# A limit on how many weight tiles are under way in the DMA queue, from tile 100 on

**Trace summary.** One profiled execution on the slowest core, in us unless ns is written; L12 is line 12 of the kernel. 1 busy time (PEld: TensorE's weight loads), 2 busy tenths in 40 slices (PEclk: granted clock), 3 DMA queues, 4 the chain that ended last, 5 costly groups with the idle time before them and its releaser, 6 DMA issues.

```text
span 688.2 us, 8372 instructions; the slowest of 8 cores (684.7 to 688.2 us)
## 1 busy us (share of the span) xinstructions
PE 631.5 (92%) x3081; PEld 406.5 (59%) x3081; DVE 592.4 (86%) x787; ACT 523.7 (76%) x674; POOL 1.0 (0%) x8
## 2 busy tenths in 40 slices
PE   4999999999999999999999998889979898888974
PEld 2456598569796655555557565445546555545641
DVE  3779955997899999899999998888888888979897
ACT  4689756776778877698979887777777777777783
POOL 0000000000000000000000000000000000000000
PEclk9999999999999999999999999999999999999998
DMA  8999999999899999999999999999999999999970
GB/s 270 332 343 341 345 330 339 343 343 344 291 330 340 341 336 346 332 344 347 334 346 331 344 342 339 345 334 342 332 349 345 340 333 339 347 341 344 330 249 35
DMA packets 31965, 225.03 MB, mean 327 GB/s; under 512 B 3559, under 2 KB 3687, under 8 KB 4979
## 3 DMA queue, kind: packets, MB, share of 16 engines
q1 hardware_dynamic: 31832, 223.93, 95.9%
q10 hardware_dynamic: 93, 0.57, 0.3%
HBM read 223.97 MB, written 0.52 MB: 326 GB/s over the span
## 4 chain that ended last, share of the span: by engine, by line
DMA 41%; PE 36%; DVE 13%; ACT 6%; issue 3%; SPq 0%; ACTq 0%; DVEq 0%
DMA raw<-w_all 41%; PE ps L1071 34%; DVE w_lo L618 7%; ACT w_hi L363 3%; DVE ff L834 2%; DVE raw_lo L618 2%; ACT staged L381 1%; PE ps L1096 1%; ACT qg_hi L387 0%; ACT probs L408 0%; ACT hid_tok L483 0%; DVE least L678 0%; ACT w_lo L363 0%; PE ps L1143 0%; DVE y_lo L751 0%
## 5 line engine op out<-in xcount | busy, mean ns | idle before, releaser
L618 DVE TENSOR_TENSOR w_lo<-raw,w_hi 128x1024 fp32r<-128x1024 f32 x394 | 465.0, 1219 | 68.3 <-ACT w_hi L363 65.9
L363 ACT ACTIVATE w_hi<-raw 128x1024 fp32r<-128x1024 f32 x408 | 419.5, 1058 | 118.1 <-DMA raw<-w_all 73.9
L1071 PE MATMUL ps<-w_hi,x_hi 128*66 128x512 f32 x342 | 137.0, 401 | 0.7 <-issue 0.3
L1071 PE MATMUL ps<-w_hi,x_lo 128*66 128x512 f32 x342 | 135.9, 398 | 0.0
L1071 PE MATMUL ps<-w_lo,x_hi 128*66 128x512 f32 x342 | 109.4, 399 | 3.2 <-DVE w_lo L618 2.9
L1071 PE MATMUL ps<-w_hi,ext_hi 128*68 128x512 f32 x160 | 64.5, 403 | 10.0 <-ACT w_hi L363 9.9
L1071 PEld LDWEIGHTS ps<-w_lo,x_hi 128*66 128x66 f32 x342 | 46.3, 138 | 39.2 <-DVE w_lo L618 8.8
L1071 PEld LDWEIGHTS ps<-w_hi,x_hi 128*66 128x66 f32 x342 | 47.3, 139 | 34.3 <-issue 3.4
L1071 PEld LDWEIGHTS ps<-w_hi,x_lo 128*66 128x66 f32 x342 | 47.4, 139 | 31.1 <-issue 1.4
L1071 PE MATMUL ps<-w_hi,ext_lo 128*68 128x512 f32 x160 | 63.8, 399 | 0.0
L1071 PE MATMUL ps<-w_lo,h_t 128*128 128x512 f32 x154 | 54.3, 435 | 1.9 <-DVE w_lo L618 0.7
(11 more groups left out here) (184 smaller groups left out, 660.1 us busy)
## 6 DMA issues: line engine op xcount, KB each, us to landing
raw<-w_all SPq DMA_DIRECT2D x202, 1024.0 KB, 32.3
raw<-x_scores SPq DMA_DIRECT2D x4, 1024.0 KB, 28.6
raw<-x_sums SPq DMA_DIRECT2D x4, 1024.0 KB, 21.1
raw<-w_all SPq DMA_DIRECT2D x2, 512.0 KB, 7.9
raw<-w_all SPq DMA_DIRECT2D x4, 256.0 KB, 24.7
ext_raw<-x_ext_t SPq DMA_DIRECT2D x1, 544.0 KB, 3.6
z<-x_tok ACTq DMA_DIRECT2D x1, 528.0 KB
out<-z SPq DMA_DIRECT2D x2, 256.0 KB, 2.0
```

The source lines that it names most:

```text
L363: act.activation(high_part(i), raw[SLOT[n]][:, HW * (i % 2):HW * (i % 2) + HW], ACT.Copy).then_inc(half_hi, 1)
L618: dve.tensor_tensor(low_part(i), raw[SLOT[n]][:, HW * (i % 2):HW * (i % 2) + HW], high_part(i).bitcast(F32), ALU.subtract).then_inc(half_l ...
L1071: return pe.matmul(dst, left, right, start=start, stop=stop)
```

**Starting point.**

| | before |
|---|---|
| time, median of 2 runs | 690.79 us (690.65 to 690.93) |
| the profiled execution: its time, its span | 690.16 us, 688.2 us |
| spans of the 8 cores | 684.7 to 688.2 us |
| busy share of TensorE, VectorE, ScalarE | 92%, 86%, 76% |
| busy share of the 16 DMA engines in the weights' queue | 95.9% |
| read from HBM by this core | 223.97 MB, 326 GB/s over the span |
| the chain that ended last, by engine | DMA 41%, TensorE 36%, VectorE 13%, ScalarE 6% |
| SyncE waits for a slot (VectorE's count) | 485.2 us in 182 waits |

**Task.**

```python
def reference(x, ...):                              # x: (1, 512, 2048)
    mix = hybrid_mixer(x, w_in, b_gates, w_sc_conv, mh_gain, w_out)
    x = layer_norm(alpha * x + mix, ln1_g, ln1_b)   # alpha = 2 ** 0.25
    ff = conv_ffn(x, w_up, w_ffn_conv, b_ffn_conv, w_down)
    return layer_norm(alpha * x + ff, ln2_g, ln2_b)

def hybrid_mixer(x, w_in, ...):
    proj = einsum('bsd,dn->bsn', x, w_in)           # n = 3*1024 + 4*1024 + 8
    # short gated convolution y = B * conv3(C * h) on 1024 columns,
    # mLSTM with 4 heads of 256 on the other 1024
    return einsum('bsd,de->bse', concatenate([y_conv, y_mlstm]), w_out)

def conv_ffn(x, w_up, w_ffn_conv, b_ffn_conv, w_down):
    hid = causal_dwconv(einsum('bsd,df->bsf', x, w_up), w_ffn_conv, b_ffn_conv)
    val, gate = hid[..., :5632], hid[..., 5632:]
    return einsum('bsf,fd->bsd', silu(gate) * val, w_down)
```

**Patch.** Ahead of the load of tile n, SyncE also waits until tile n-4 (n from 100 to 129), n-3 (130 to 179) or n-2 (180 to 211) has landed from all DMA engines. Each tile's load adds 16 to its slot's semaphore; `USES` is how many tiles went to that slot before, so that the count below is that tile's own. Nothing else is changed: the same loads, slots, order and arithmetic.

```diff
 WHOLE = (211,)
+
+UNDER_WAY = ((100, 4), (130, 3), (180, 2))
+
+
+def ahead(n):
+
+    return next((count for first, count in reversed(UNDER_WAY) if n >= first), None)
...
                 if BEFORE[n] is not None:
                     sp.wait_ge(half_lo, 2 * BEFORE[n] + 2)
+                if ahead(n) is not None:
+                    landed = n - ahead(n)
+                    sp.wait_ge(raw_in[SLOT[landed]], 16 * USES[landed])
                 if n == 0:
```

**Forecast.** The prediction took the arrival of weights through busy DMA engines as the bound, the end hanging on the slowest of 16. 690.8 - 3 regained + 0.5 lost to gaps = 688.3 us, 8 times in 10 between 683 and 694.

**Effect.** New time over old: 1.0106, so slower.

The changed kernel is slower by about one per cent: 699.64 us (median of 11 runs) beside 691.92 us for the kernel before (10 runs). The ratio is 1.0106, with a 95% interval of 1.0084 to 1.0128, or 7.3 us on 691.9. The forecast was 688.3 us and its range ended at 694.

A forecast was written before the change was run, and what follows sets the result against it.

The forecast's parts named there:

- What bounds the end: Last third: arrival of weights bounds the kernel, a 1,024 KB tile every 3.05 us at 344 GB/s, DMA engines always busy.
- The gain from keeping the engines together: Tiles 180 to 211: engines ahead are held back, laggards partly catch up; 3 of 6 us regained and carried to the end.
- 6 us of lead: Tiles 180 to 211: what the engines ahead give up, about 6% of the 98 us these tiles take.
- the lag of 6 to 8 us: Near the end, after 660 us: estimated distance of the slowest DMA engine behind the mean one.
- The catching up: With half the engines idle, the rate per busy share rose from 344 to 359 GB/s, 4%, so laggards partly catch up.
- The loss from gaps: With two tiles under way: the slowest engine's 3.05 us of work covers an issue of about 2.0 us; 0.5 us lost.
- the sum: Whole kernel: 690.8 us less 3 us regained plus 0.5 us lost to gaps, 688.3 us.
- The way to the other side: Last 32 tiles: the lagging engine changes, waits leave others dry, 0.3 us a tile, about 700 us; no chance of its own.
- Slower by over 2%: Whole kernel: the outcome of a time more than 2% longer than before, given a chance of 0.06.

**Why the prediction was wrong.**

**What bounds the end: right.** It said that the arrival of weights bounds the last third, a tile every 3.05 us with all DMA engines busy, and that the end hangs on the slowest of the 16. Before, DMA moved 342 GB/s from 600 to 640 us with a busy share of 1.00; after, a loss of arrival went through to the end nearly in full (7.0 us at tile 210, 7.3 us in the time).

**The gain from keeping the engines together: right in mechanism, and its size was met elsewhere.** The engines that are ahead are held back, and 3 of their 6 us of lead were taken as regained in the last 32 tiles, with two under way. In the changed kernel tile 179, the last with three under way, landed 1.8 us earlier than before, because its last engine was 1.9 instead of 4.4 us behind the middle one; after it nothing was gained. With the limit at three tiles up to the end the kernel took 0.9951 of the time before, 3.4 us less. That 3.4 is so near the forecast's 3 is in part luck: the lag of 6 to 8 us was read from core 5, and at tiles 190 to 210 the last engine is 9.2 us behind the middle one there but only 3.6 to 4.4 us on six of the eight cores. The catching up was also priced from a mean over two unlike stretches: before, core 5's DMA is 89% busy at 306 GB/s from 660 to 665 us and 30% busy at 118 GB/s from 665 to 670, which is 344 and 393 GB/s per busy share and not 359 throughout.

**The loss from gaps: wrong, and this decides.** The step that failed is that with two tiles under way the slowest engine has 3.05 us of work to cover an issue of about 2.0 us, "so it should hardly run dry", put into the sum as 0.5 us. The 2.0 us were right: with one tile under way a tile landed 4.9 us after its issue, 1.9 more than its transfer. But the sum looked at the slowest engine alone. By an estimate from these numbers, an engine that is more than about 1.4 us ahead has nothing to do until the next load, and the first and the last engine of a tile were 1.43 us apart. The rests grow that way, from about 0.1 us after a landing on engines close to the last one to 0.3 us on those more than 1.2 us ahead; so even the slowest were not wholly covered. The engines rested 6.5% of the time instead of 0.5%, and the first packet of a load took 566 instead of 395 ns (matched by time). A tile took 3.38 instead of 3.11 us, 8.8 us over the last 31 tiles where the sum had 0.5.

**The way to the other side: its price was right, its weight was not.** As the strongest rival the prediction named waits that leave the engines ahead dry, 0.3 us a tile over 32 tiles and 700 us; 0.27 us and 699.64 us were measured. The 0.3 us was worked out from no row, so it is luck that it fits. Its reason was that the lagging engine changes from tile to tile; the traces don't name the engines, so that part is neither shown nor refuted. Slower by over 2% did not come, as said, but the range of 683 to 694 us left this rival out: it was too narrow on the upper side when 3.05 us of work had to cover 2.0 us of turnaround and engines that were taken to be 6 us apart.

The main cause of the measured outcome is the last stage, two whole tiles under way from tile 180 on, which is too little to keep the 16 engines busy over the turnaround of a load. With three kept to the end DMA moved 338 GB/s from 600 to 640 us and the time was 0.9951 of that before; with two, 305 GB/s and 1.0106; with two from 180 on and no limit ahead of it 1.0127; with one, 205 GB/s and 756.75 us beside 701.04. That each wait asks for all 16 engines is not the cause by itself, since the kernel with three has the same waits. Why two are too few is shown less far: the rests of the engines account for most of the loss (0.22 of 0.27 us a tile), but with the same 2 MB in halves of 1024 columns the engines hardly rested and the kernel was no faster (1.0180), its smaller packets being slower per byte.

**What to carry to other kernels.**

Before putting a limit on the loads under way, compare what is still queued when a load is issued with the turnaround plus the distance between the first and the last engine, not with the turnaround alone. Here, with three tiles under way, two of 3.1 us are queued against 1.9 and 2.6 us, and nothing was lost; with two, one of 3.1 us is queued against 1.9 and 1.4 us, and a tenth of the bandwidth was lost. This comparison is an estimate that fits these two cases; other counts and sizes were not measured, and it failed to foretell loads in halves. Such a limit can pay a little, here 0.5%, where a full queue lets the 16 engines of a tile drift 5 to 8 us apart and the work waits for the last one. Read the time from issue to landing and divide it by the tiles under way: 9.3 / 3 = 3.1 us was the rate of the full queue, 6.7 / 2 = 3.4 us was not.

**What the runs showed of the hardware.**

- An engine that has run dry pays twice: with one tile under way it moved nothing for 2.0 us a tile, and its first 8 KB packet then took 769 ns on average, the others 316. The median packet takes 309 ns in every kernel with whole tiles (26.5 GB/s an engine), but in a full queue on 8 cores the mean is 386 ns and one in twenty is above 736 ns (core 2).
- In a full queue the engines of one tile land 7.7 us apart near the end (12.8 us on core 5, 6.4 to 8.4 us on the others), though together they keep 334 to 344 GB/s on every core. Limits of three, two and one tile bring the distance to 2.56, 1.43 and 0.46 us.
- Loads of 64 partitions, 0 to 63 and 64 to 127 in turn, ran at 220 GB/s with all engines busy, though both kinds were under way at once: the two did not make up for each other.
- Halves by columns with 2 MB under way kept the engines 97 to 101% busy at 270 to 325 GB/s, the cores far apart. On core 2, the slowest, 4 KB packets took 159 ns in the median and 228 ns in the mean. Why was not found.
